# Three edits around a gate table: GpSimd's order, turned choices, and where the expert buffers lie

## The chip, the cores and the metric
One core of one Trainium2 chip runs the whole layer in one launch. The metric is the device time of that launch in microseconds, the median over several runs. All data are float32; a product that must keep float32 precision is made of three TensorE products of split operands (a high part that TensorE takes at full rate, and a low part, the rest).

## What is computed
A hybrid layer over 1024 tokens of width 1024: RMSNorm, one combined projection, a pooling mixer and a sliding-window attention, gated and projected back, and then a product-key expert layer (PEER) with 16384 single-neuron experts. The part that matters here:

```python
q = (ht @ w_q).reshape(T, PEER_HEADS, PEER_QDIM)
s1 = jnp.einsum('thd,kd->thk', q[..., :PEER_HALF], keys_1)
s2 = jnp.einsum('thd,kd->thk', q[..., PEER_HALF:], keys_2)
v1, i1 = lax.top_k(s1, PEER_TOPK)
v2, i2 = lax.top_k(s2, PEER_TOPK)
cand = (v1[..., :, None] + v2[..., None, :]).reshape(T, PEER_HEADS, -1)
vals, ci = lax.top_k(cand, PEER_TOPK)
gates = jax.nn.softmax(vals, axis=-1)
...
u = jnp.take(expert_down, eb, axis=0)
act = jax.nn.gelu(jnp.einsum('td,thkd->thk', hb, u))
y = jnp.einsum('thk,thkd->td', gb * act, jnp.take(expert_up, eb, axis=0))
```

Each token has 8 heads with 16 chosen experts each, every one named by two of 128 keys. After the expert layer come a residual add and a last RMSNorm.

## The kernel before, in words
The kernel has three blocks, one after the other, with a barrier of all engines between them: `mixer`, `gate_table`, `experts`. Each block gives every engine its own program, and the engines meet through semaphores; an engine works its list strictly in order.

**mixer** runs over two groups of 512 tokens. Its 58 weight tiles per group go through a ring of three buffers: SP loads a tile, ScalarE makes the high part `whi` (`tile_high`, L610), GpSimd the low part `wlo` (`tile_low`, L800), TensorE uses both. After the query projections (`pq`, 16 tiles, two per head) each head's choice is made by VectorE (`top_keys`, `top_pairs`: maxima, places, and at the end two tensors of `hits`, L1029) and by GpSimd (`choose(g, hd, 0)` and `choose(g, hd, 1)`, L825 and L829, which turn the hits into key numbers in `sel`). VectorE may overwrite `itopf` (L1013) for the next head only when GpSimd has counted `chosen` for this one. In the second group TensorE also computes 12 down tiles of the experts ahead (`PRE`), into scratch memory in HBM. For these it needs the transposed tokens of one block from the first group, the **lead**: SP loads them, ScalarE copies their high part (L770, after the eighth `ss` of the group), GpSimd subtracts to get the low part (L909, `lead_low`), and TensorE waits for `lead_low` before the precomputed tiles. GpSimd's own list in that stretch is: for each of eight heads `choose(.., 0)`, one weight tile, `choose(.., 1)`, two weight tiles; at head 0 the lead's low part stands between the first weight tile and `choose(.., 1)`.

**gate_table** makes, for the five blocks of tokens that are treated densely (640 tokens), a table of all 128 x 128 gates of each token. TensorE first turns the two choices and the gates of the five blocks (15 transposes, L1221), ScalarE copies an iota (L1235) and the turned columns `t_cols` (three copies, L1237). Then 160 quads of four tokens run through VectorE (one-hot comparison, L1255), GpSimd (times the gate, L1264), TensorE (product, L1228) and ScalarE (to the buffer `t_out`, L1244). SP writes a chunk of 16 quads to HBM (L1212, ten chunks of 4 MB, two halves of `t_out` by turns) and at the end waits for the last chunks to land (L1214), so the barrier waits too. At the block's start SP issues the first loads of the experts (`first_loads`): the first down and up tiles, indices, gates, five blocks of y, the final gain, and one row block each of h2 and x2.

**experts** runs over 64 pairs of 128 x 2 experts. For the dense tokens TensorE makes the activations from a down tile (L1512 to L1514, 58 pairs; the other six come from `PRE`), ScalarE the gelu (L1568), VectorE multiplies with the pair's gates from the table (L1700) and TensorE multiplies with the up tile (L1528 to L1530). ScalarE and GpSimd split every tile (L1551 and L1465 for down, L1557 and L1469 for up). TensorE's order is: both halves of pair 0's down product, then pair 1's down halves between the up products of pair 0. Beside this, the other three blocks of tokens are done by gathering: GpSimd issues 768 indirect loads of rows (L1458) into a ring `up` of eight buffers, and VectorE takes the dot product (L1652) or accumulates (L1664). GpSimd issues no gather before it has split the first half of pair 1's down tile. SP's list begins with the gates of pair 0 (`load_gates(0)`), the two halves of pair 1's down tile, its up tile, and the gates of pairs 1 and 2.

The buffers of `experts` are placed over the mixer's, from the end of `hT`/`hlo` on. In the kernel before, all buffers that are written only in `experts` lie first, over the gate table's own (`t_cols`, `hot`, `t_out`), and those that `first_loads` fills lie behind them.

Of the kernel before, what the change touches and what calls it, by code (L numbers as in the profile page):

```python
# [6 lines left out]
P = 128  # L7
# [110 lines left out]
def mixer(nc, io, scr):  # L118

    with ExitStack() as ctx:  # L120
# [30 lines left out]
        gate_all = place("gate", [P, ND, NSEL])  # L151
        end_choice = room + here()
# [39 lines left out]
        carry = place("carry", [P, NPOOL, PAD])  # L192

# [95 lines left out]
        pre_out = [sem(f"pre_out{i}") for i in range(2)]  # L289

# [307 lines left out]

        @block.scalar
        def _(act):  # L600
# [174 lines left out]
            for i in range(NPRE):  # L775
# [7 lines left out]
                if i == NPRE - RING - 1:  # L783
                    gates_exp(NG - 1)

        @block.gpsimd
        def _(pool):
# [66 lines left out]
            for g in range(NG):  # L854
# [309 lines left out]
    return {"const": const, "sel": sel_all, "gate": gate_all, "hT": hT, "hlo": hlo, "end_h": end_h, "end_choice": end_choice}  # L1164
# [4 lines left out]
QUADS = TC // 4  # L1169


def gate_table(nc, io, scr, kept, late):
# [3 lines left out]
    const, sel, gate = kept["const"], kept["sel"], kept["gate"]  # L1176
    with ExitStack() as ctx:
        taken = [kept["end_choice"]]

        def sb(name, shape, dt=F32):  # L1180
            at = taken[0]
            size = 4
            for n in shape[1:]:
                size *= n
            taken[0] += (size + 31) // 32 * 32
            assert taken[0] <= late["first_at"]
            return nc.alloc_sbuf_tensor_at(name, shape, dt, offset=at)

# [3 lines left out]
        cols = sb("t_cols", [P, 3, DT])  # L1192
        hot = sb("hot", [P, ROH, 2, 4, P])
        out = sb("t_out", [P, 2, NPAIR, 2, TC])
        banks = [ctx.enter_context(nc.psum_tensor(f"tbank{i}", [P, 512], F32)) for i in range(ROH)]
        tturn = ctx.enter_context(nc.psum_tensor("tturn", [P, 3 * ND + 1, P], F32))
        iota = tturn[:, 3 * ND]
# [4 lines left out]
        chunk_out = [sem(f"chunk_out{i}") for i in range(2)]  # L1202
# [4 lines left out]
        def _(sp):  # L1207
            late["first_loads"](sp)
            for c in range(NTC):
                sp.wait_ge(quad_kept, QUADS * (c + 1))  # L1210
                dst = scr["table"][:, :, c].rearrange("q p n -> p q n")
                sp.dma_start(dst, out[:, c % 2].rearrange("p q e t -> p q (e t)")).then_inc(chunk_out[c % 2], 16)  # L1212
# [35 lines left out]
        def _(dve):  # L1248
            dve.wait_ge(cols_ready, 3)
# [9 lines left out]
        def _(pool):  # L1259
            pool.wait_ge(cols_ready, 3)  # L1260
# [33 lines left out]
def places_of_experts(nc, io, scr, kept, ctx):  # L1294
# [16 lines left out]
    late["up"] = sb("up", [P, RU, D])  # L1311
    late["tdown_hi"], late["tdown_lo"] = sb("tdown_hi", [P, 2, D], F32R), sb("tdown_lo", [P, 2, D], F32R)
    late["tup_hi"], late["tup_lo"] = sb("tup_hi", [P, 2, 2, D], F32R), sb("tup_lo", [P, 2, 2, D], F32R)
    late["gates"] = sb("gates", [P, 2, NTC, 2, TC])
    late["w"] = sb("w", [P, 2, DT])
    late["w_hi"], late["w_lo"] = sb("w_hi", [P, 2, 2, DT], F32R), sb("w_lo", [P, 2, 2, DT], F32R)
    late["act"], late["stat"] = sb("e_act", [P, DB, NSEL]), sb("e_stat", [P, 5, ND])


    late["first_at"] = taken[0]  # L1320
# [519 lines left out]
```

## Time and profile before
| what | value |
| --- | --- |
| median of three runs | 3048.07 us (3045.82 to 3058.03) |
| profiled execution, its own time | 3049.72 us |
| its span | 3047.9 us |
| mean granted TensorE clock in it | 0.969 |
| busy: TensorE / VectorE / GpSimd / ScalarE | 2848.6 / 2341.2 / 2125.1 / 936.1 us |
| moved by DMA | 717.92 MB, mean 236 GB/s |

Times in the views are microseconds from the span's start. PE is TensorE's matmul, PEld its weight loads, DVE is VectorE, ACT is ScalarE, POOL is GpSimd, SPq is SP's DMA queue. A line of the timeline gives the start, the length, the engine, the line of the code, the operation, what it writes and reads, how many instructions are merged, and in brackets the idle time before it with what ended that.

### The profile page before, as it was taken

What the parts mean: (1) busy time and instruction counts of PE and PEld (TensorE: products, weight loads), DVE (VectorE), ACT (ScalarE), POOL (GpSimd) and SP (SyncE); (2) the same over time, 40 slices, a digit from 0 to 9 for tenths busy, and PEclk for the clock granted to TensorE, in tenths of its full rate; (3) what the DMA queues carried; (4) which work ended last, traced back from release to release, by engine and by line L of the source; (5) the groups of instructions that cost most, each with busy time, mean ns of one, the idle gap of its engine ahead of it and who ended that gap; (6) DMA issues with size and microseconds to landing.
All of it is one profiled execution on the core that took longest, in us unless ns stands there. A gap on an engine that the chain in (4) does not pass through costs nothing. (4 is left out here: it accounts for less than half of the span.)

```text
span 3047.9 us, 40168 instructions
## 1 busy us (share of the span) xinstructions
PE 2848.6 (93%) x15235; PEld 2480.3 (81%) x15235; DVE 2341.2 (77%) x4348; ACT 936.1 (31%) x1355; POOL 2125.1 (70%) x1552
## 2 busy tenths in 40 slices
PE   7999899999899799699999998999999989999996
PEld 6688777687679688689988997899899979988995
DVE  1332398346389899388998998899899979989998
ACT  4232433232332399322222222222222222222221
POOL 4334586348568799578887886888688858878883
PEclk9899999899899899899999999999999999999998
DMA  4112412122323388789998998899899979989996
GB/s 145 36 64 95 166 65 69 34 70 84 115 74 99 121 236 236 257 313 339 345 336 308 346 338 299 323 347 346 306 338 338 345 268 343 346 308 334 333 339 221
DMA packets 267568, 717.92 MB, mean 236 GB/s; under 512 B 20848, under 2 KB 104048, under 8 KB 267376
## 3 DMA queue, kind: packets, MB, share of 16 engines
q0 software_dynamic: 110912, 403.75, 35.6%
q1 hardware_dynamic: 156464, 311.61, 30.4%
q8 instruction: 121, 1.98, 0.3%
q14 instruction: 71, 0.58, 0.1%
HBM read 657.86 MB, written 57.41 MB: 235 GB/s over the span
## 5 line engine op out<-in xcount | busy, mean ns | idle before, releaser
L1512 PE MATMUL abank<-m_hT,tdown_hi 128*128 128x384 f32 (+1 forms) x1856 | 575.9, 310 | 29.9 <-POOL tdown_lo L1465 21.3
L1514 PE MATMUL abank<-m_hT,tdown_lo 128*128 128x384 f32 (+1 forms) x1856 | 576.2, 310 | 0.0
L1513 PE MATMUL abank<-m_hlo,tdown_hi 128*128 128x384 f32 (+1 forms) x1856 | 575.5, 310 | 0.0
L800 POOL TENSOR_TENSOR m_wlo<-m_raw,m_whi 128x1024 fp32r<-128x1024 f32 x128 | 309.4, 2425 | 376.5 <-ACT m_whi L610 373.4
L1528 PE MATMUL ybank<-tup_hi,w_hi 128*128 128x512 f32 x1280 | 510.2, 399 | 47.7 <-DVE e_y L1711 34.0
L1664 DVE SCALAR_TENSOR_TENSOR acc<-up,e_act,acc 128x1024 f32<-128x1024 f32 x381 | 489.6, 1285 | 68.0 <-DMA up<-in_up,e_idx 47.3
L1652 DVE CUSTOM_DVE_ANT_0 up<-up,acc 128x1024 f32<-128x1024 f32 x384 | 457.6, 1215 | 90.7 <-DMA up<-in_down,e_idx 89.5
L1529 PE MATMUL ybank<-tup_lo,w_hi 128*128 128x512 f32 x1280 | 509.0, 398 | 0.0
L1530 PE MATMUL ybank<-tup_hi,w_lo 128*128 128x512 f32 x1280 | 507.5, 397 | 0.0
L1458 POOL DMA_INDIRECT up<-in_up,e_idx x384 | 398.0, 1037 | 105.8 <-issue 86.8
L1458 POOL DMA_INDIRECT up<-in_down,e_idx x384 | 398.0, 1036 | 99.3 <-issue 81.9
L1711 DVE TENSOR_TENSOR e_y<-e_y,ybank 128x512 f32<-128x512 f32 x640 | 409.2, 678 | 6.2 <-PE ybank L1530 6.1
L1512 PEld LDWEIGHTS abank<-m_hT,tdown_hi 128*128 128x128 f32 x1856 | 354.0, 191 | 40.0 <-POOL tdown_lo L1465 21.5
L1465 POOL TENSOR_TENSOR tdown_lo<-e_tdown,tdown_hi 128x1024 fp32r<-128x1024 f32 x116 | 281.2, 2425 | 128.4 <-ACT tdown_hi L1551 126.9
L1513 PEld LDWEIGHTS abank<-m_hlo,tdown_hi 128*128 128x128 f32 x1856 | 353.7, 191 | 8.8
L1469 POOL TENSOR_TENSOR tup_lo<-e_tup,tup_hi 128x1024 fp32r<-128x1024 f32 x128 | 309.0, 2414 | 71.2 <-ACT tup_hi L1557 69.1
L1514 PEld LDWEIGHTS abank<-m_hT,tdown_lo 128*128 128x128 f32 x1856 | 353.5, 190 | 0.0
L1568 ACT ACTIVATE w<-abank 128x256 f32<-128x256 f32 x232 | 88.9, 435 | 852.0 <-PE abank L1514 852.0
L431 PE MATMUL bank<-m_hT,m_whi 128*128 128x512 f32 (+2 forms) x848 | 327.7, 386 | 19.2 <-POOL m_wlo L800 15.5
L1528 PEld LDWEIGHTS ybank<-tup_hi,w_hi 128*128 128x128 f32 x1280 | 245.2, 192 | 102.2 <-DVE e_y L1711 39.8
L432 PE MATMUL bank<-m_hlo,m_whi 128*128 128x512 f32 (+2 forms) x848 | 320.5, 378 | 0.0
L433 PE MATMUL bank<-m_hT,m_wlo 128*128 128x512 f32 (+2 forms) x848 | 320.4, 378 | 0.0
(225 smaller groups left out, 4721.1 us busy)
## 6 DMA issues: line engine op xcount, KB each, us to landing
e_tup<-in_up SPq DMA_DIRECT2D x128, 512.0 KB, 6.5
m_raw<-in_tiles SPq DMA_DIRECT2D x116, 512.0 KB, 3.3
e_tdown<-in_downT SPq DMA_DIRECT2D x116, 512.0 KB, 6.2
all_table<-t_out SPq DMA_DIRECT2D x10, 4096.0 KB, 16.3
gates<-all_table SPq DMA_DIRECT2D x64, 640.0 KB, 4.8
m_raw<-in_downT SPq DMA_DIRECT2D x12, 512.0 KB, 3.7
up<-in_down,e_idx POOLq DMA_INDIRECT x384, 6.8
up<-in_up,e_idx POOLq DMA_INDIRECT x384, 6.7
```

The source lines that it names most:

```text
L431: nc.tensor.matmul(out, a, c, start=first, stop=False)
L432: nc.tensor.matmul(out, a, d, start=False, stop=False)
L1458: nc.gpsimd.indirect_dma_start(up[:, n % RU], None, io["up" if kind == "up" else "down"], bass.IndirectOffsetOnAxis(idx[:, b, k:k + 1], 0) ...
L1512: nc.tensor.matmul(out, tdown_hi[:, q, at], h2T_hi[:, k, a:b], start=k == 0, stop=False)
L1513: nc.tensor.matmul(out, tdown_hi[:, q, at], h2T_lo[:, a:b, at], start=False, stop=False)
L1514: ins = nc.tensor.matmul(out, tdown_lo[:, q, at], h2T_hi[:, k, a:b], start=False, stop=k == KD - 1)
L1528: nc.tensor.matmul(out, w_hi[:, r, q, ts], tup_hi[:, r, q, ds], start=q == 0, stop=False)
L1529: nc.tensor.matmul(out, w_hi[:, r, q, ts], tup_lo[:, r, q, ds], start=False, stop=False)
L1530: ins = nc.tensor.matmul(out, w_lo[:, r, q, ts], tup_hi[:, r, q, ds], start=False, stop=q == 1)
L1652: nc.vector.tensor_tensor_reduce(out=src, in0=src, in1=h2_row[:], scale=1.0, scalar=0.0, op0=ALU.mult, op1=ALU.add, accum_out=act_of[:, b, ...
L1664: nc.vector.scalar_tensor_tensor(out=acc[:], in0=src, scalar=act_of[:, b, k:k + 1], in1=acc[:], op0=ALU.mult, op1=ALU.add).then_inc(row_us ...
L1711: nc.vector.tensor_tensor(part, part, ybank[n % 2 * 2 + i][:], ALU.add).then_inc(y_added, 1)
```

## The change
Three edits.

1. In GpSimd's list the lead's low part stands at head 2 instead of head 0.
2. The two choices are turned by TensorE at the end of `mixer` (ten transposes, after the last `chosen`), and ScalarE copies them there to `cols`; `gate_table` turns the gates alone. VectorE then waits only for the iota, GpSimd only for the one copy of the gates.
3. SP no longer waits for the last chunks at the end of `gate_table`. The buffers of `experts` that are needed at once lie where `t_out` is not; the ring `up` lies over the half of `t_out` that the even chunks use, and the second buffers of the double-buffered tiles with the final gain over the half of the odd ones. The last chunk goes out in two transfers, the first of them with pairs 0 to 7. Waits stand where a buffer or a chunk is first used: on SP before the gates of pair 0 (all chunks but the rest of the last) and before those of pair 1 (the rest), on GpSimd before the split that precedes the gathers (even chunks), on ScalarE before the second up tile's high part (odd chunks). Pair 1's down tile is loaded ahead of pair 0's gates, and the final gain is loaded after the gates of pair 2.

```diff
+            pe.wait_ge(lead_in, 64)
+            pe.wait_ge(pre_kept, NPRE)
+            pe.wait_ge(chosen, NG * PH)
+            for n in range(2 * ND):
+                ins = nc.tensor.transpose(banks[n // 4][:, n % 4 * P:(n % 4 + 1) * P], sel_all[:, n // ND, n % ND], ident)
+            ins.then_inc(sel_turned, 1)
...
+            act.wait_ge(sel_turned, 1)
+            flat = cols[:, 0:2].rearrange("p i n -> p (i n)")
+            for n in range(0, 2 * DT, 512):
+                size = min(512, 2 * DT - n)
+                nc.scalar.activation(flat[:, n:n + size], banks[n // 512][:, 0:size], ACT.Copy).then_inc(sel_kept, 1)
...
-                        if hd == 0:
+                        if hd == 2:
                             pool.wait_ge(lead_high, 1)
...
-            for i in range(2):
-                sp.wait_ge(chunk_out[i], 16 * (NTC // 2))
+                src = out[:, c % 2].rearrange("p q e t -> p q (e t)")
+                if c == NTC - 1:
+                    sp.dma_start(dst[:, 0:SOON], src[:, 0:SOON]).then_inc(first_out, 16)
+                    dst, src = dst[:, SOON:], src[:, SOON:]
+                sp.dma_start(dst, src).then_inc(chunk_out[c % 2], 16)
...
-            for i in range(3):
-                for t in range(ND):
-                    src = sel[:, i, t] if i < 2 else gate[:, t]
-                    ins = nc.tensor.transpose(tturn[:, i * ND + t], src, const[:, C_IDENT:C_IDENT + P])
+            for t in range(ND):
+                ins = nc.tensor.transpose(tturn[:, t], gate[:, t], const[:, C_IDENT:C_IDENT + P])
...
+            nc.scalar.activation(iota, const[:, C_IOTA:C_IOTA + P], ACT.Copy).then_inc(iota_ready, 1)
             act.wait_ge(turned, 1)
-            nc.scalar.activation(iota, const[:, C_IOTA:C_IOTA + P], ACT.Copy).then_inc(iota_ready, 1)
-            for i in range(3):
-                nc.scalar.activation(cols[:, i].rearrange("p (t c) -> p t c", t=ND), tturn[:, i * ND:(i + 1) * ND],
-                                     ACT.Copy).then_inc(cols_ready, 1)
+            nc.scalar.activation(cols[:, 2].rearrange("p (t c) -> p t c", t=ND), tturn[:], ACT.Copy).then_inc(cols_ready, 1)
...
-            dve.wait_ge(cols_ready, 3)
             dve.wait_ge(iota_ready, 1)
...
-            pool.wait_ge(cols_ready, 3)
+            pool.wait_ge(cols_ready, 1)
...
-            load_gates(0)
             for q in range(2):
                 load_tdown(1, q)
+            sp.wait_ge(chunk_out[0], 16 * (NTC // 2))
+            sp.wait_ge(chunk_out[1], 16 * (NTC // 2 - 1))
+            sp.wait_ge(first_out, 16)
+            load_gates(0)
             for q in range(2):
                 load_tup(1, q)
+            sp.wait_ge(chunk_out[1], 16 * (NTC // 2))
             load_gates(1)
             load_tdown(2, 0)
             load_gates(2)
+            sp.dma_start(gfin[:], io["gfin"]).then_inc(gfin_in, 16)
...
             pool.wait_ge(idx_in, 16)
+            pool.wait_ge(chunk_out[0], 16 * (NTC // 2))
             down_rest(1, 0)
...
+                if p == 1:
+                    act.wait_ge(chunk_out[1], 16 * (NTC // 2))
+                nc.scalar.activation(tup_hi[p % 2][:, q], tup[:, q], ACT.Copy).then_inc(up_high, 1)
```

The rest of the diff gives the buffers their new places and splits each double-buffered tile into two tensors; no instruction changes its size by it.

## Rows read from the trace of the kernel before
**Rows 1.** Windows; columns: length, busy PE, PEld, DVE, ACT, POOL, PEclk, DMA, GB/s.
```profile
930.00:1017.00 87.00, 85.08 (x567) 83.17 (x567) 85.52 (x441) 16.69 (x28) 69.31 (x51) 1.00 0.26 86
1042.60:1053.00 10.40, 10.38 (x65) 10.07 (x66) 9.44 (x9) 6.99 (x8) 8.46 (x9) 0.74 0.99 400
1225.90:1242.50 16.60, 0.00 (x0) 0.00 (x0) 0.00 (x0) 0.00 (x0) 0.00 (x0) 0.59 0.88 253
1400.00:3030.00 1630.00, 1579.96 (x8614) 1423.29 (x8612) 1473.55 (x1893) 391.30 (x570) 1267.56 (x930) 0.99 0.90 326
```
**Rows 2.** Timeline of POOL, 855 to 882 us, and its last instruction in the mixer.
```profile
860.76 2.41 POOL L800 TENSOR_TENSOR m_wlo<-m_raw,m_whi 128x1024 fp32r<-128x1024 f32 x1
873.55 2.40 POOL L909 TENSOR_TENSOR m_hlo<-m_x,m_hT 128x1024 fp32r<-128x1024 f32 x1 [10.37 <-ACT m_hT L770]
...
880.95 0.29 POOL L829 TENSOR_TENSOR m_sel<-m_hits 128x64 f32<-128x64 f32 x1
...
1033.53 0.29 POOL L829 TENSOR_TENSOR m_sel<-m_hits 128x64 f32<-128x64 f32 x1
```
**Rows 3.** Timeline of DVE at two heads of the second group.
```profile
867.73 0.19 DVE L1009 CAST m_spot<-m_ctop 128x64 f32<-128x64 uint32 x1
881.39 0.23 DVE L1013 CAST m_itopf<-m_itop 128x128 f32<-128x128 uint32 x1 [13.48 <-POOLq L833]
881.54 2.37 DVE L1016 CAST m_cijf<-m_cij 128x128 f32<-128x128 uint32 x1
...
950.67 2.39 DVE L1009 CAST m_spot<-m_ctop 128x64 f32<-128x64 uint32 x1
```
**Rows 4.** Timeline of all engines at the gate table's start.
```profile
1034.61 2.37 PE L1221 MATMUL tturn<-m_const,m_sel 128*128 128x128 f32 x10 [17.20 <-PEq L120]
1036.77 1.22 PE L1221 MATMUL tturn<-m_const,m_gate 128*128 128x128 f32 x5
1038.25 1.87 ACT L1237 ACTIVATE t_cols<-tturn 128x640 f32<-128x640 f32 x3
1041.53 4.36 POOL L1264 TENSOR_TENSOR hot<-hot,t_cols 128x512 f32<-128x512 f32 x4 [7.71 <-DVE hot L1255]
1042.62 2.72 PE L1228 MATMUL tbank<-hot 128*128 128x128 f32 x11 [4.62 <-POOL hot L1264]
```
**Rows 5.** Timeline of all engines at the gate table's end.
```profile
1204.45 21.39 ACT L1244 ACTIVATE t_out<-tbank 128x512 f32<-128x512 f32 x19
1207.82 18.40 SPq L1212 DMA_DIRECT2D all_table<-t_out  x2
1242.52 1.06 ACT L1551 ACTIVATE tdown_hi<-e_tdown 128x1024 fp32r<-128x1024 f32 x1 [16.69 <-PEq L1177]
```
**Rows 6.** DMA issues of the whole run: count, KB each, us to landing.
```profile
all_table<-t_out SPq DMA_DIRECT2D x10, 4096.0 KB, 16.3
gates<-all_table SPq DMA_DIRECT2D x64, 640.0 KB, 4.8
```
**Rows 7.** The same of 1034 to 1062 us alone: the experts' first loads.
```profile
e_tdown<-in_downT SPq DMA_DIRECT2D x2, 512.0 KB, 3.7
...
e_x<-all_x SPq DMA_DIRECT2D x1, 512.0 KB, 12.3
```
**Rows 8.** Timeline of all engines at the experts' start, 1255 to 1265 us.
```profile
1255.52 1.06 ACT L1551 ACTIVATE tdown_hi<-e_tdown 128x1024 fp32r<-128x1024 f32 x1
...
1256.09 0.82 DVE L1700 TENSOR_TENSOR w<-w,gates 128x640 f32<-128x640 f32 x1 [33.65 <-ACT w L1568]
...
1263.89 0.83 DVE L1700 TENSOR_TENSOR w<-w,gates 128x640 f32<-128x640 f32 x1 [6.98 <-ACT w L1568]
...
1264.01 0.35 PE L1512 MATMUL abank<-m_hT,tdown_hi 128*128 128x256 f32 x1 [0.95 <-ACT w L1568]
```
**Rows 9.** The page's costliest groups: the two that take gathered rows.
```profile
L1664 DVE SCALAR_TENSOR_TENSOR acc<-up,e_act,acc 128x1024 f32<-128x1024 f32 x381 | 489.6, 1285 | 68.0 <-DMA up<-in_up,e_idx 47.3
L1652 DVE CUSTOM_DVE_ANT_0 up<-up,acc 128x1024 f32<-128x1024 f32 x384 | 457.6, 1215 | 90.7 <-DMA up<-in_down,e_idx 89.5
```

More of the change, by code:

```diff
@@ L151, in mixer @@
         gate_all = place("gate", [P, ND, NSEL])
+        at_cols = here()
         end_choice = room + here()
@@ L192, in mixer @@
         carry = place("carry", [P, NPOOL, PAD])
+        cols = place("cols", [P, 3, DT], F32, at_cols)
         pre = place("pre", [P, 2, DT], F32, at_q)
@@ L1169 @@
 QUADS = TC // 4
+SOON = 8
 def gate_table(nc, io, scr, kept, late):
@@ L1175, in gate_table @@
     NQUAD = NTC * QUADS
-    const, sel, gate = kept["const"], kept["sel"], kept["gate"]
+    const, cols, gate = kept["const"], kept["cols"], kept["gate"]
+    chunk_out, first_out = late["chunk_out"], late["first_out"]
     with ExitStack() as ctx:
[L1178 to L1187, printed above, removed]
         def sem(name):
             return ctx.enter_context(nc.semaphore(name))
-        cols = sb("t_cols", [P, 3, DT])
-        hot = sb("hot", [P, ROH, 2, 4, P])
-        out = sb("t_out", [P, 2, NPAIR, 2, TC])
+        hot = nc.alloc_sbuf_tensor_at("hot", [P, ROH, 2, 4, P], F32, offset=kept["at_hot"])
+        assert kept["at_hot"] + ROH * 2 * 4 * P * 4 <= late["out_at"]
+        out = nc.alloc_sbuf_tensor_at("t_out", [P, 2, NPAIR, 2, TC], F32, offset=late["out_at"])
         banks = [ctx.enter_context(nc.psum_tensor(f"tbank{i}", [P, 512], F32)) for i in range(ROH)]
-        tturn = ctx.enter_context(nc.psum_tensor("tturn", [P, 3 * ND + 1, P], F32))
-        iota = tturn[:, 3 * ND]
+        tturn = ctx.enter_context(nc.psum_tensor("tturn", [P, ND, P], F32))
+        iota = ctx.enter_context(nc.psum_tensor("tiota", [P, P], F32))[:]
         turned, cols_ready, iota_ready = sem("t_turned"), sem("t_cols_ready"), sem("t_iota_ready")
@@ L1310, in places_of_experts @@
     late = {}
-    late["up"] = sb("up", [P, RU, D])
[L1312 to L1320, printed above, removed]
+    late["tdown_hi"], late["tdown_lo"] = sb("tdown_hi", [P, 2, D], F32R), sb("tdown_lo", [P, 2, D], F32R)
+    late["w"] = sb("w", [P, 2, DT])
+    late["act"], late["stat"] = sb("e_act", [P, DB, NSEL]), sb("e_stat", [P, 5, ND])
+    by_parity = ("gates", [P, NTC, 2, TC], F32), ("tup_hi", [P, 2, D], F32R), ("tup_lo", [P, 2, D], F32R), (
+        "w_hi", [P, 2, DT], F32R), ("w_lo", [P, 2, DT], F32R)
+    for name, shape, dt in by_parity:
+        late[name] = [sb(f"{name}0", shape, dt)]
+    late["out_at"] = taken[0]
+    late["up"] = sb("up", [P, RU, D])
+    for name, shape, dt in by_parity:
+        late[name] += [sb(f"{name}1", shape, dt)]
+    late["gfin"] = sb("gfin", [P, D])
+    assert taken[0] >= late["out_at"] + 4 * 2 * NPAIR * 2 * TC
     for name, shape, dt in (("idx", [P, DB, NSEL], I32), ("gate", [P, DB, NSEL], F32), ("x2", [P, D], F32), ("h2", [P, D], F32),
-                            ("gfin", [P, D], F32), ("tdown", [P, 2, D], F32), ("tup", [P, 2, D], F32), ("y", [P, ND, D], F32)):
+                            ("tdown", [P, 2, D], F32), ("tup", [P, 2, D], F32), ("y", [P, ND, D], F32)):
         late[name] = sb(f"e_{name}", shape, dt)
@@ L1325, in places_of_experts @@
         late[f"{name}_in"] = sem(f"e_{name}_in")
+    late["chunk_out"], late["first_out"] = [sem(f"chunk_out{i}") for i in range(2)], sem("first_out")
     for name in ("tdown", "tup"):
@@ L1358, in experts @@
         late[f"{n}_in"] for n in ("idx", "gate", "x2", "h2", "gfin", "y", "tdown", "tup"))
+    chunk_out, first_out = late["chunk_out"], late["first_out"]
     with ExitStack() as ctx:
@@ L1527, in up_product @@
                     for q in range(2):
[L1528 to L1530 removed]
+                        nc.tensor.matmul(out, w_hi[r][:, q, ts], tup_hi[r][:, q, ds], start=q == 0, stop=False)
+                        nc.tensor.matmul(out, w_hi[r][:, q, ts], tup_lo[r][:, q, ds], start=False, stop=False)
+                        ins = nc.tensor.matmul(out, w_lo[r][:, q, ts], tup_hi[r][:, q, ds], start=False, stop=q == 1)
                     ins.then_inc(y_ready, 1)
```

24 lines of the change are left out of this document (9 added, 15 removed).

## The prediction
> **What bounds the kernel now.** I read the stages first. The span of 3047.9 us falls into the mixer (to 1034 us), the gate table (to 1226) and the experts (to the end). The windows show what limits each. In 930 to 1017 us VectorE is busy 85.5 of 87 us and GpSimd 69.3, so VectorE's choosing paces the mixer's end. In 1225.9 to 1242.5 no engine does anything and only the DMA is busy. In 1400 to 3030 TensorE, VectorE and the DMA are all near full [rows 1]. An edit pays here if it moves the start of that long stage; nothing in the diff changes what a pair of experts costs.
>
> Next come the timelines at the places the diff touches. At head 0 of the second group GpSimd ends `tile_low` at 863.17, stands idle for 10.37 us until ScalarE has copied the lead's high part, makes the low part (2.40), and only then does the second half of `choose` for head 0, which ends at 881.24 [rows 2]. VectorE had been ready for head 1 at 867.92 and waited 13.48 us for exactly that [rows 3]. With VectorE the pacemaker, this wait goes straight into the mixer's end: GpSimd's last choice ends at 1033.82 [rows 2]. TensorE had then been idle for 17.2 us; after that the table starts in a fixed order, five blocks of turns each for two choices and the gates, ScalarE's copies, VectorE, GpSimd, first product at 1042.62, 8.80 us after the last choice [rows 4]. At the table's end ScalarE keeps its last quad at 1225.84, the last chunk is issued at once, and ScalarE's next instruction is at 1242.52, 16.69 us later [rows 5]: the time that 4 MB take to land, about 16 us [rows 6].
>
> **Term 1, the lead's low part.** Nothing is removed or added, one instruction moves two heads on. Without it the second half of head 0 follows at 863.2. In the trace of before that half takes 5.3 us (875.95 to 881.24 [rows 2]), so it ends near 868.6 to 868.8, and VectorE waits 0.9 us instead of 13.48: 12.6 us less. VectorE is next in line as the bound itself, so this stays. At head 2 the operand is long there, so GpSimd pays only the 2.40. It has room: 17.7 of 87 us idle in the stretch [rows 1]. TensorE waits for the low part before its precomputed tiles, but at head 2 GpSimd makes it just ahead of the weights of the first two of those tiles, which TensorE needs as well, so that wait is no later than one it has anyway. TensorE also had 17.2 us to spare at the end [rows 4].
>
> What the extra 2.40 us does to VectorE beside it is the unknown. The cast of line 1009 takes 0.19 us at 867.73, with GpSimd idle, and 2.39 at 950.67, beside GpSimd; the cast of line 1016 takes 2.37 at 881.54 [rows 3]. A VectorE cast thus sits out a GpSimd instruction. At head 2 the same crossing comes with GpSimd 2.4 us later in its work. Bounds: 0, if the cast meets a gap, and 2.4. The other way, head 1's cast may be spared its 2.2 us, as GpSimd now has gaps there while it waits for ScalarE's high parts. I take half of the 2.4, 1.2 us lost, and nothing for the other. **Term 1: 12.6 - 1.2 = 11.4 us, bounds 10.2 and 15.0** (12.6 + 2.4).
> The Trainium skill, page "SBUF — State Buffer", section "Who interferes with whom", speaks against the new place: of a VectorE cast and a GpSimd instruction that meet, the second "fully blocks". By it alone the loss is the whole 2.4 us and the forecast 1.2 us higher; the rows agree with the rule, and leave open only whether the two meet.
>
> **Term 2, choices turned at the mixer's end.** Ten of the fifteen turns and two thirds of the copies move ahead of the barrier, but they still start after the last choice; what is gained is only what no longer stands in line. From the last choice on: ten turns 2.37, copies of 1280 columns 1.25 (two thirds of 1.87), barrier 0.79 (1033.82 to 1034.61), five gate turns 1.22, one copy 0.62, GpSimd's product 1.09 (4.36 for four), in all 7.34, and some 0.4 us (an estimate) for five handovers: 7.8 against 8.80 [rows 4]. VectorE's first comparison and the iota copy now lie beside the gate turns. The added waits of TensorE and ScalarE have nothing behind them but the block's end; SP's and GpSimd's own lists there don't change. **Term 2: 1.0 us, bounds 0 and 1.5.** The table's 160 quads keep their pace.
>
> **Term 3, no wait for the last chunks.** SP issues the last chunk as two transfers (0.36 us each, the first of two issues inside 18.40 us ending at 1226.2 [rows 5]) and the barrier follows, so the experts start about 0.7 + 0.8 = 1.5 us after ScalarE's last quad instead of 16.7: **15.2 us**. It holds only if nothing that is needed early waits on the DMA. Call the block's start s (1242.5 before). The chunk still lands some 16 us after its issue, s + 15. The loads behind it on SP's queue come in turn: of fourteen loads issued in a row at the table's start the first two landed after 3.7 us and the last after 12.3 [rows 7]. At 400 GB/s [rows 1] a half megabyte takes 1.3 us, so the two halves of the next down tile land at s + 16.3 and s + 17.6, and the first pair's gates at s + 19.3.
> - Wanted: ScalarE split the first half at s + 13.0 and TensorE took it at s + 21.5 [rows 8]. Now 16.3 + 1.06 (ScalarE) + 2.4 (GpSimd, as the low part above) = s + 19.8: hidden, with 1.7 us left.
> - Wanted: VectorE multiplied the first gates at s + 13.6 (0.82 us) and the second half waited for TensorE until about s + 21.4 [rows 8]. Now the first half ends at s + 20.1: hidden, with 1.3 us left.
> - The gathers stand behind the first half's split on GpSimd and begin some 3.5 us late against s, but after two of them GpSimd must wait for the second half anyway, which TensorE sets. Only the first rows feel it.
> - The other added waits: GpSimd's on the even chunks, ahead of the gathers, is for a chunk issued 18 us earlier [rows 5], over by then. SP's for the first eight pairs is over before the loads behind it could go; that for the last chunk holds up the second pair's gates, wanted much later, and g_final, which moves behind them and is wanted after 256 rows. ScalarE's, ahead of the second up tile, comes at about s + 24, past s + 15.
> If each queued load kept a latency of its own (4.8 us for the gates [rows 6]), the gates would land near s + 22.4; their product, 0.82 us, would end at s + 23.2 and that of the second half at s + 24.0, where it ended at s + 22.2 before [rows 8], and 1.8 us would be lost. If the barrier is nearer 0.4 us and TensorE, with some 15 us less of idle time behind it, starts at its upper clock (0.59 was granted in the idle stretch [rows 1]), up to 2 us come on top. **Term 3: 15.2 us, bounds 13.4 and 17.2.** The placing of the buffers itself adds no instruction.
>
> **Sum.** 11.4 + 1.0 + 15.2 = 27.6 us. The profiled execution took 3049.72 us with a span of 3047.9, 1.65 above the median of 3048.07; its span would be 3020.3 and the median **3020.5 us** (-0.9%). The bounds give 23.6 to 33.7 us, 3014 to 3025; the three runs of before lie 12 us apart, so some 5 us go on each side.
>
> **Rivals.**
> *The queue takes the place of the wait.* If the loads behind the last chunk land too late for TensorE's second pair (15 us after s, plus far slower reads while the chunk drains), term 3 goes and 12.4 us stay: 3035.7. For it: SP's queue is served in turn [rows 7], and the margins are 1.7 and 1.3 us. Against it: to lose all of it the loads would have to be 15 us later than worked out. Chance 0.1.
> *GpSimd doesn't pass the gain on.* If at heads 0 to 2 it waits for ScalarE's high parts, which follow TensorE at its pace, or the shifted crossing comes back at every head, term 1 is lost and 16.2 us stay: 3031.9. For it: GpSimd's split of a weight tile can start only when ScalarE's half is there, and ScalarE's only when TensorE has left the buffer; against it: in 930 to 1017 us VectorE, not GpSimd, is at 98% [rows 1]. Chance 0.12; it lies on the 0.5% line, so half of it counts as faster.
> *Slower: the gathers.* VectorE's waits for gathered rows are 89.5 + 47.3 = 136.8 us [rows 9], with the DMA busy 0.90 of the stage [rows 1]. The ring `up` now lies where the table's even chunks were, the gathers start behind the last chunk, and the row stream stands 3.5 us differently against the pairs. If that made these waits grow by half, 68 us, the kernel would take 3089; from a fifth more (27.6 / 136.8) it decides. Against it: no row is gathered more or elsewhere in memory, and 10% of the DMA is free to catch up. Chance 0.04.
>
> **How the numbers follow.** Forecast 0.74, rivals 0.1, 0.12, 0.04. The likeliest case is 3020.5. The range, 3011 to 3035, takes in the bounds with the spread and the second rival; what it leaves out is the first and third rival and the tails. A measurement of this kernel can tell some 0.5% (15.2 us) from no change: faster 0.74 + 0.06 = 0.80, same 0.10 + 0.06 = 0.16, slower 0.04.
>
> **What would show it.** Right: VectorE's 13.5 us at line 1013 falls to about 1; the lead's low part runs near 905 us with no idle time before it; GpSimd's last choice ends near 1022; first table product 7.8 us after it; ScalarE's first split about 1.5 us after its last quad, and the second pair's down tile landing after the chunk with TensorE not waiting for it. Wrong: TensorE's second pair more than 22.5 us after the block's start (21.5 before [rows 8]), line 1009 longer at every head, or more waiting for rows after 1300 us.

## Result and profile after

The changed kernel takes **3023.87 us** (median of 4 runs, 3019.19 to 3025.55) against 3051.16 us for the kernel before in the same comparison (4 runs, 3045.82 to 3058.03): a ratio of 0.9906, interval 0.9892 to 0.992, or 27.3 us less. The forecast was 27.6 us less. It put the median at 3020.5 us, counted from 3048.07 for the kernel before; in this comparison both medians lie 3.1 to 3.4 us higher. The profiled execution of after took 3019.19 us with a span of 3017.4; the one of before had 3047.9, so these two spans are 30.5 us apart.

Windows of the changed kernel, columns as in [rows 1]:
```profile
930.00:1009.00 79.00, 76.66 (x510) 74.72 (x508) 77.76 (x406) 14.98 (x25) 64.93 (x49) 1.00 0.27 91
1033.70:1044.10 10.40, 10.35 (x72) 9.70 (x72) 9.89 (x10) 7.89 (x8) 9.23 (x9) 0.86 1.04 408
1216.00:1217.40 1.40, 0.00 (x0) 0.00 (x0) 0.00 (x0) 0.01 (x1) 0.00 (x0) 1.00 0.34 105
1400.00:3000.00 1600.00, 1550.79 (x8475) 1398.55 (x8474) 1441.73 (x1859) 386.52 (x562) 1245.10 (x914) 0.99 0.90 327
```
VectorE still paces the mixer's end (77.76 of 79 us) and the long stage is what it was: 97% TensorE, 90% VectorE, DMA 0.90. The idle stretch between table and experts has shrunk from 16.6 us to 1.4. In the table's first 10.4 us 72 matmuls fit where 65 did, at a granted clock of 0.86 where it was 0.74 [rows 1]. Both figures are means of TensorE's two levels: from the first product the clock stays at the lower one (0.50, 1.2 GHz) for 2.8 us here and for 5.4 us before, and at the upper one (1.00, 2.4 GHz) behind that.

GpSimd's timeline at heads 0 to 2 of the second group, and its last choice:
```profile
862.98 2.40 POOL L817 TENSOR_TENSOR m_wlo<-m_raw,m_whi 128x1024 fp32r<-128x1024 f32 x1
865.33 2.38 POOL L842 TENSOR_TENSOR m_hits<-m_hits,m_itopf 128x1024 f32<-128x1024 f32 x1
...
870.47 0.30 POOL L846 TENSOR_TENSOR m_sel<-m_hits 128x64 f32<-128x64 f32 x1
...
910.15 2.38 POOL L926 TENSOR_TENSOR m_hlo<-m_x,m_hT 128x1024 fp32r<-128x1024 f32 x1
912.49 2.40 POOL L842 TENSOR_TENSOR m_hits<-m_hits,m_itopf 128x1024 f32<-128x1024 f32 x1
...
1025.99 0.29 POOL L846 TENSOR_TENSOR m_sel<-m_hits 128x64 f32<-128x64 f32 x1
```
The second half of head 0 now follows the weight tile at once (before, 10.37 us idle and the lead stood between them [rows 2]). The lead's low part (line 926) runs at 910.15 with no idle time ahead of it.

VectorE's timeline beside it:
```profile
865.38 2.58 DVE L1015 TENSOR_TENSOR m_cand<-m_vtop 128x224 f32<-128x224 f32 x1
...
873.64 0.23 DVE L1030 CAST m_itopf<-m_itop 128x128 f32<-128x128 uint32 x1
...
874.55 2.28 DVE L1038 TENSOR_SCALAR m_spot<-m_cijf 128x64 f32<-128x64 f32 x1
...
889.99 0.38 DVE L1015 TENSOR_TENSOR m_cand<-m_vtop 128x224 f32<-128x224 f32 x1
...
912.54 2.60 DVE L1015 TENSOR_TENSOR m_cand<-m_vtop 128x224 f32<-128x224 f32 x1
```
The cast that waited 13.48 us [rows 3] (now line 1030) waits for nothing. At the head where the lead stands, line 1015 takes 2.60 us instead of the 0.38 it takes one head earlier: it started 0.05 us after GpSimd's product at 912.49 and ended 0.25 us after it.

The table's start, all engines:
```profile
1026.47 2.36 PE L608 MATMUL bank<-m_const,m_sel 128*128 128x128 f32 x10 [16.61 <-POOLq L850]
1028.87 1.36 ACT L801 ACTIVATE m_cols<-bank 128x512 f32<-128x512 f32 x3 [6.71 <-PE bank L608]
1030.54 1.30 PE L1228 MATMUL tturn<-m_const,m_gate 128*128 128x128 f32 x5 [1.71 <-PEq L120]
1031.88 0.70 ACT L1243 ACTIVATE m_cols<-tturn 128x640 f32<-128x640 f32 x1 [1.08 <-PE tturn L1228]
1032.66 4.03 POOL L1268 TENSOR_TENSOR hot<-hot,m_cols 128x512 f32<-128x512 f32 x4 [6.38 <-ACT m_cols L1243]
1033.75 11.51 PE L1235 MATMUL tbank<-hot 128*128 128x128 f32 x80 [1.91 <-POOL hot L1268]
```
From the last choice's end (1026.28) to the first table product are 7.47 us instead of 8.80 [rows 4]. TensorE stands still for 1.71 us between the two groups of turns and for 1.91 us ahead of the first product, where before it waited 4.62 us there.

The table's end and the experts' start, all engines:
```profile
1194.62 21.39 ACT L1249 ACTIVATE t_out<-tbank 128x512 f32<-128x512 f32 x19
1216.03 0.36 SPq L1221 DMA_DIRECT2D all_table<-t_out  x1
1216.43 0.58 SPq L1223 DMA_DIRECT2D all_table<-t_out  x1
...
1217.44 2.00 ACT L1569 ACTIVATE tdown_hi<-e_tdown 128x1024 fp32r<-128x1024 f32 x2 [1.43 <-PEq L1196]
...
1220.95 6.55 SPq L1409 DMA_DIRECT2D e_tdown<-in_downT  x2
1227.63 0.35 SPq L1422 DMA_DIRECT2D gates<-all_table  x1
...
1231.25 1.06 ACT L1569 ACTIVATE tdown_hi<-e_tdown 128x1024 fp32r<-128x1024 f32 x1 [0.70 <-DMA e_tdown<-in_downT]
...
1234.92 0.83 DVE L1720 TENSOR_TENSOR w<-w,gates 128x640 f32<-128x640 f32 x1 [22.31 <-DMA gates<-all_table]
...
1238.91 0.35 PE L1530 MATMUL abank<-m_hT,tdown_hi 128*128 128x256 f32 x1 [0.95 <-ACT w L1588]
```
ScalarE's first split comes 1.43 us after its last quad (16.69 before [rows 5]). Against that start, s = 1217.44, ScalarE waits 0.70 us for the next down tile at s + 13.8, VectorE's first product with gates moves from s + 13.6 to s + 17.5, and TensorE takes the second pair at s + 21.5 as before [rows 8].

DMA issues around the table's end (1195 to 1240 us: count, KB each, us to landing):
```profile
all_table<-t_out SPq DMA_DIRECT2D x1, 4096.0 KB, 13.9
all_table<-t_out SPq DMA_DIRECT2D x1, 3584.0 KB, 13.9
all_table<-t_out SPq DMA_DIRECT2D x1, 512.0 KB, 3.0
```
The rest of the last chunk lands at 1216.4 + 13.9 = 1230.3, s + 12.9.

The page's groups that take gathered rows:
```profile
L1684 DVE SCALAR_TENSOR_TENSOR acc<-up,e_act,acc 128x1024 f32<-128x1024 f32 x381 | 489.7, 1285 | 65.9 <-DMA up<-in_up,e_idx 43.4
L1672 DVE CUSTOM_DVE_ANT_0 up<-up,acc 128x1024 f32<-128x1024 f32 x384 | 457.0, 1215 | 97.8 <-DMA up<-in_down,e_idx 95.2
```
The waits for rows are 43.4 + 95.2 = 138.6 us, 1.8 more than the 136.8 of [rows 9].

**Where the 30.5 us between the spans lie**, by landmarks in both traces:

| stretch | before | after | gained |
|---|---|---|---|
| start to head 0's first product in GpSimd's choice, second group | 855.26 | 857.48 | -2.22 |
| from there to the last choice's end (term 1) | 178.56 | 168.80 | 9.76 |
| last choice's end to first table product (term 2) | 8.80 | 7.47 | 1.33 |
| first table product to last quad's end | 183.21 | 182.26 | 0.95 |
| last quad's end to the experts' first split (term 3) | 16.69 | 1.43 | 15.26 |
| first split to the end | 1805.38 | 1799.96 | 5.42 |

The first row is scatter: over the twelve profiled kernels of this study that start lies between 853.8 and 857.6 us. The last row is the question that the experiments take up first.

### The profile page after: what moved, and what is told of

It is laid out like the page before. It is cut to its first block, busy times and chain, and to the rows that moved or that the text cites. A ratio compares the mean times of both kernels' runs of the same rounds, so it can differ in the third digit from the quotient of the medians.

```text
span 3017.4 us, 40171 instructions
## 1 busy us (share of the span) xinstructions
PE 2844.6 (94%) x15235; PEld 2477.6 (82%) x15235; DVE 2336.3 (77%) x4348; ACT 937.1 (31%) x1356; POOL 2124.3 (70%) x1552
## 4 chain that ended last, share of the span: by engine, by line
PE 34%; DVE 8%; POOL 7%; DMA 6%; issue 3%; ACT 1%; DVEq 0%; SPq 0%; ACTq 0%
PE abank L1530 6%; PE abank L1532 6%; PE abank L1531 6%; PE ybank L1546 6%; PE ybank L1547 5%; PE ybank L1548 5%; POOL up L1475 3%; DVE acc L1684 3%; DMA up<-in_down,e_idx 3%; POOL tdown_lo L1482 2%; DMA up<-in_up,e_idx 2%; DVE up L1672 2%; DVE e_y L1731 1%; POOL tup_lo L1486 1%; DMA w<-all_pre 1%
## 5 line engine op out<-in xcount | busy, mean ns | idle before, releaser
L1684 DVE SCALAR_TENSOR_TENSOR acc<-up,e_act,acc 128x1024 f32<-128x1024 f32 x381 | 489.7, 1285 | 65.9 <-DMA up<-in_up,e_idx 43.4
L1672 DVE CUSTOM_DVE_ANT_0 up<-up,acc 128x1024 f32<-128x1024 f32 x384 | 457.0, 1215 | 97.8 <-DMA up<-in_down,e_idx 95.2
## 6 DMA issues: line engine op xcount, KB each, us to landing
all_table<-t_out SPq DMA_DIRECT2D x9, 4096.0 KB, 14.7
```

The lines of the kernel that those rows point to most:

```text
L1672: nc.vector.tensor_tensor_reduce(out=src, in0=src, in1=h2_row[:], scale=1.0, scalar=0.0, op0=ALU.mult, op1=ALU.add, accum_out=act_of[:, b, ...
L1684: nc.vector.scalar_tensor_tensor(out=acc[:], in0=src, scalar=act_of[:, b, k:k + 1], in1=acc[:], op0=ALU.mult, op1=ALU.add).then_inc(row_us ...
```

## Experiments

All comparisons with an interval stand against runs of the kernel before on the same chip. The first four kernels ran there together. Experiments 6 to 9 rest on one profiled execution of each kernel and are read by their stretches, not by their totals (3026.9 to 3029.2 us, and 3019.2 us with the lead at the end of head 0).

**1. The changed kernel again.** Is the shorter experts' stage (5.4 us) part of the change?

> The changed kernel once more, on the chip on which the next three run. Theory (the three terms add, the long stage is only moved): ratio to before 0.990 to 0.992; from ScalarE's first split of a down tile to the end of the span 1799 to 1808 us, scattered around the 1805.4 of before. Rival (the early start also shortens the experts' stage, as the 1800.0 of the first profile suggests): 1801 us or less again.

Measured: 3025.17 us (6 runs), before 3052.91 (14 runs), ratio 0.9903 (0.9887 to 0.992), 27.7 us less. In this profile the stage from the first split to the end took 1803.62 us; head 0 to the last choice 168.77, last choice to first product 7.48, last quad to first split 1.43. The three short stretches repeat within 0.03 us; the 5.4 us do not. Over the twelve profiled kernels, before and after included, this stage took 1799.9 to 1810.5 us with no order by the edits (1810.1 with the mixer's edit alone, 1799.9 in experiment 9, whose experts' block is the changed kernel's). So those 5.4 us are scatter, and the change is the three terms.

**2. The lead back at head 0.** Term 1 taken out of the changed kernel.
```diff
-                        if hd == 2:
+                        if hd == 0:
```


> The changed kernel with the lead's low part back at head 0. Theory (VectorE paces the mixer's end and passes the wait on): VectorE's wait at the cast of itopf is 13.5 us again, GpSimd's last choice ends 9 to 10 us later against its start of head 0, the time is 9.8 us above the changed kernel's (about 3033 where that takes 3023.5). Rival (GpSimd or TensorE would have bounded the mixer's end anyway): the last choice ends less than 3 us later.

Measured: 3034.74 us, ratio 0.9945 (0.9924 to 0.9966), 9.6 us above the changed kernel. Timeline of GpSimd, then the waits of 800 to 1035 us (total, times, longest):
```profile
874.49 2.40 POOL L926 TENSOR_TENSOR m_hlo<-m_x,m_hT 128x1024 fp32r<-128x1024 f32 x1 [10.37 <-ACT m_hT L782]
```
```profile
DVE m_itopf L1030 <- POOLq L850: 13.5, 1, 13.5
```
Both waits of before are back, and head 0 to the last choice is 178.59 us again. Term 1 is worth 9.6 to 9.8 us.

**3. The wait for the last chunks back.** Term 3 taken out.
```diff
                 sp.dma_start(dst, src).then_inc(chunk_out[c % 2], 16)
+            for i in range(2):
+                sp.wait_ge(chunk_out[i], 16 * (NTC // 2))
```


> The changed kernel with SP's wait for the last chunks back at the gate table's end; buffers, loads and the split chunk as changed. Theory (the wait is the whole of the third term): ScalarE's first split 16 us after its last quad instead of 1.4, the time 13 to 15 us above the changed kernel's (about 3038), as pair 1's loads then no longer stand behind a chunk. Rival (the queue gives most of it back, so removing the wait brought little): less than 6 us above.

Measured: 3038.12 us (9 runs), ratio 0.995 (0.9931 to 0.9969), 12.95 us above the changed kernel. ScalarE's timeline:
```profile
1204.92 7.81 ACT L1251 ACTIVATE t_out<-tbank 128x512 f32<-128x512 f32 x7
...
1227.05 2.00 ACT L1571 ACTIVATE tdown_hi<-e_tdown 128x1024 fp32r<-128x1024 f32 x2 [14.32 <-PEq L1196]
```
The wait returns as 14.32 us, not the 16.69 of before, so taking it away is worth 14.32 - 1.43 = 12.9 us here. The other 2.4 us of term 3 came with the rest of the edit, as a faster landing. The DMA issue of the last chunk's rest here, then of the whole last chunk in the kernel before:
```profile
all_table<-t_out SPq DMA_DIRECT2D x1, 3584.0 KB, 13.1
```
```profile
all_table<-t_out SPq DMA_DIRECT2D x1, 4096.0 KB, 15.9
```
Here the rest goes out 0.4 us behind the first part, so all has landed 13.5 us after the first issue, 2.4 us sooner than before. The other chunks point the same way: the median 4 MB chunk takes 14.7 or 14.8 us in the ten kernels with the new placing of `t_out`, and 16.3 [rows 6] and 16.1 in the two with the old one. Why a chunk lands sooner from there wasn't tried.

**4. The lead before head 0.** If the lead at head 2 costs VectorE 2.35 us, a place before the first head should save it. ScalarE copies the high part after the fourth sum instead of the eighth; GpSimd subtracts between the last two query tiles.
```diff
-                    if not more and n == 7:
+                    if not more and n == 3:
...
+                if g + 1 == NG:
+                    through("pq", 7)
+                    pool.wait_ge(lead_high, 1)
+                    nc.gpsimd.tensor_tensor(...).then_inc(lead_low, 1)
                 for hd in range(PH):
...
-                        if hd == 2:
-                            pool.wait_ge(lead_high, 1)
-                            nc.gpsimd.tensor_tensor(...).then_inc(lead_low, 1)
```


> The changed kernel with the lead made before head 0: ScalarE copies its high part after the fourth ss instead of the eighth, GpSimd makes the low part in the idle time of 4 us between two weight tiles, before any choice. Theory (beside a busy VectorE the 2.4 us of the lead cost VectorE 2.3 us through blocked instructions, and only there): from head 1's to head 7's first choice on GpSimd 132.6 us instead of 134.95, and the mixer ends 2.3 us earlier against head 0's start; the time 2 us lower, too little for the rounds to tell. Rival (the 2.3 us come from elsewhere, for example from head 0's later start or from the casts of head 1): 134 us or more.

Measured: 3029.94 us, ratio 0.9916 (0.9897 to 0.9935): not less than the changed kernel's 0.9903, the intervals overlap. GpSimd's timeline:
```profile
849.63 2.39 POOL L922 TENSOR_TENSOR m_hlo<-m_x,m_hT 128x1024 fp32r<-128x1024 f32 x1
...
857.37 3.30 POOL L842 TENSOR_TENSOR m_hits<-m_hits,m_itopf 128x1024 f32<-128x1024 f32 x1 [1.17 <-DVE m_hits L1047]
...
879.92 3.32 POOL L842 TENSOR_TENSOR m_hits<-m_hits,m_itopf 128x1024 f32<-128x1024 f32 x1 [3.26 <-DVE m_hits L1047]
...
1024.97 0.29 POOL L846 TENSOR_TENSOR m_sel<-m_hits 128x64 f32<-128x64 f32 x1
```
VectorE's timeline at head 0, here and then in the changed kernel:
```profile
834.85 0.87 DVE L996 MAX8 m_vtop<-m_s 128x8 f32<-128x128 f32 x4 [17.66 <-ACT m_s L771]
...
849.64 2.43 DVE L1026 TENSOR_SCALAR m_cij<-m_ctop 128x64 uint32<-128x64 uint32 x1
```
```profile
836.02 0.87 DVE L995 MAX8 m_vtop<-m_s 128x8 f32<-128x128 f32 x4 [17.65 <-ACT m_s L771]
...
850.80 0.18 DVE L1025 TENSOR_SCALAR m_cij<-m_ctop 128x64 uint32<-128x64 uint32 x1
```
The half of the expectation that was about head 2 held: from head 1 to head 7 are 132.81 us, as before the change (132.60) and unlike the changed kernel (134.89). But counted from head 0's first product the mixer ends only 0.9 us sooner, not 2.3, and even this is no gain, for here the lead moves that landmark itself. VectorE was already choosing for head 0 when the lead ran: beside it line 1026 takes 2.43 us instead of 0.18, and beside the weight tile behind it the two tensors of hits take 4.45 us instead of 2.36. Counted from VectorE's first maximum of head 0, which is ahead of the lead in both kernels, the last choice ends after 190.4 us here and after 190.3 in the changed kernel. So this place saves nothing; the expectation took it for one beside which VectorE has no work.

**5. Term 1 alone**, in the kernel before.
```diff
-                        if hd == 0:
+                        if hd == 2:
```


> The kernel before with the first edit alone: the lead's low part at head 2. Theory (terms add): from head 0's first choice to the last choice 168.8 us as in the changed kernel (178.6 before), table and experts as before, so 9.8 us below before, ratio 0.9968, close to what five rounds can tell. Rival (the edit pays only together with the others): 175 us or more.

Measured: 3043.35 us (12 runs) against 3053.89 (17 runs), ratio 0.9969 (0.9956 to 0.9982), 10.5 us less. Head 0 to the last choice takes 168.77 us; the table's start (8.59 us, 8.80 in the kernel before) and the wait at its end (16.69 us) are nearly or exactly as before. Term 1 is the same alone and beside the others.

**6. The same subtraction three times more.** Is the 2.35 us lost at head 2 a chance meeting, or the price of any GpSimd instruction there? The subtraction is repeated at heads 3, 4 and 5 into a spare buffer that nothing reads; this is added work.
```diff
+                        if hd in (3, 4, 5):
+                            nc.gpsimd.tensor_tensor(... spare[:], x[:, 0], hT[:, :, TT] ..., ALU.subtract)
```


> The changed kernel with the lead's subtraction repeated at heads 3, 4 and 5 into a spare buffer that nobody reads (extra work, same result). GpSimd idles 3.27 us per head there, and the copy takes 2.4. Theory (what GpSimd adds costs VectorE, whose instructions are blocked beside it, although GpSimd has room): each repeat costs 2.3 us, so from head 1's to head 7's first choice 134.9 + 3 x 2.3 = 141.8 us. Rival (GpSimd's idle time hides it, and the 2.3 us at head 2 had another cause): 135 us.

Measured: head 1 to head 7 takes 141.53 us, 6.6 more than with one. The four heads that carry a subtraction take 24.70, 24.68, 24.77 and 24.72 us from first product to first product; head 1, which carries none, takes 22.57. VectorE's timeline at two of them:
```profile
934.90 2.60 DVE L1019 TENSOR_TENSOR m_cand<-m_vtop 128x224 f32<-128x224 f32 x1
...
959.57 2.60 DVE L1019 TENSOR_TENSOR m_cand<-m_vtop 128x224 f32<-128x224 f32 x1
```
Line 1019 (1015 of the changed kernel) is the victim each time. Each instruction of 2.4 us costs the pacemaker 2.2, although GpSimd waits some 3 us for VectorE in such a head (3.27 and 3.16 us in the changed kernel's trace).

**7. The choices turned in the table again.** Term 2 taken out of the changed kernel: turns, copies and the iota copy go back to where they were.
```diff
-            for t in range(ND):
-                ins = nc.tensor.transpose(tturn[:, t], gate[:, t], ...)
+            for i in range(3):
+                for t in range(ND):
+                    src = sel[:, i, t] if i < 2 else gate[:, t]
+                    ins = nc.tensor.transpose(tturn[:, i * ND + t], src, ...)
```


> The changed kernel with the choices turned in the gate table again, as before the change. Theory (the second term is what leaves the line): from the last choice to the first table product 8.8 us instead of 7.5, and the 160 quads after that some 0.9 us longer (183.2 instead of 182.3), since TensorE comes to them from its idle time: 1.3 to 2.2 us in all. Rival (the order at the mixer's end gives nothing): 7.5 to 7.8 us.

Measured: last choice to first product 8.59 us (7.47 with the turns ahead), and the 160 quads take 183.14 us (182.26). The window of the table's first 10.4 us:
```profile
1033.00:1043.40 10.40, 10.38 (x66) 10.05 (x67) 9.51 (x9) 7.05 (x8) 8.53 (x9) 0.75 0.94 373
```
The clock starts at 0.75 again (0.86 with the turns ahead) and 66 matmuls fit instead of 72. Before its first product TensorE stands still for 4.62 us here and for 1.91 in the changed kernel. So against this kernel term 2 is 1.1 us of chain and 0.9 us of clock, 2.0 us. The chain repeats: 7.47 or 7.48 us in all nine kernels with the turns ahead. The clock does not. In eight of the nine the quads take 182.3 to 182.6 us; in the ninth, the kernel of experiment 4, they take 183.34, although TensorE's turns and its pause of 1.91 us are the same. Its first 10.4 us:
```profile
1032.70:1043.10 10.40, 10.35 (x65) 10.19 (x65) 8.98 (x9) 6.78 (x7) 8.19 (x8) 0.70 1.02 385
```
There the lower level lasted for 6.1 us from the first product, longer than with the turns in the table (5.2 us in the kernel of this experiment).

**8. The last chunk in one transfer.** What does the split that hands over eight pairs early bring?
```diff
-                if c == NTC - 1:
-                    sp.dma_start(dst[:, 0:SOON], src[:, 0:SOON]).then_inc(first_out, 16)
-                    dst, src = dst[:, SOON:], src[:, SOON:]
                 sp.dma_start(dst, src).then_inc(chunk_out[c % 2], 16)
```
The first pair's gates then wait for the whole chunk.

> The changed kernel with the last chunk in one transfer, and pair 0's gates loaded only when all of it has landed. Theory (SP's queue is served in turn, so the gates come after the rest of the chunk in any case): VectorE's first product with the gates 17.5 to 18.5 us after ScalarE's first split (17.5 in the changed kernel), TensorE's second pair still 21.5 us after it. Rival (the early eight pairs are what hides the wait): the first product 20 us or more after it, and TensorE's first up product later than 27 us.

Measured, ScalarE's timeline and then VectorE's:
```profile
1215.74 2.00 ACT L1564 ACTIVATE tdown_hi<-e_tdown 128x1024 fp32r<-128x1024 f32 x2 [0.81 <-PEq L1196]
```
```profile
1234.15 1.27 DVE L1715 TENSOR_TENSOR w<-w,gates 128x640 f32<-128x640 f32 x1 [22.61 <-DMA gates<-all_table]
```
The first product with gates comes 18.4 us after the first split (17.5 with the split chunk), TensorE's second pair 21.8 (21.5) and the first up product 26.6 (26.2). Over the nine kernels with the split chunk the second pair comes 21.5 to 22.5 us after the first split, so 0.3 us is within the scatter. One issue less brings the experts' start 0.6 us forward, so counted from the last quad the gates are multiplied 0.3 us later and TensorE takes its second pair 0.3 us earlier: handing over eight pairs early brings nothing that the end can feel. That the gates' place on SP's queue, behind chunk and down tiles, is what sets their landing fits this and is argued.

**9. The lead elsewhere within a head.** In one kernel it stands at head 2 behind the second half of the choice, in another at the end of head 0 behind both weight tiles.
```diff
+                        choose(g, hd, 1)
                         if hd == 2:
...
-                        choose(g, hd, 1)
                         tile_low(made[0] + 2)
```
```diff
-                        if hd == 2:
+                        choose(g, hd, 1)
+                        tile_low(made[0] + 2)
+                        if hd == 0:
...
-                        choose(g, hd, 1)
-                        tile_low(made[0] + 2)
```


> The changed kernel with the lead's low part still at head 2, but behind the second half of the choice instead of ahead of it, so that this half starts where it does at other heads. In the changed kernel VectorE's second sum for the candidates took 2.60 us there instead of 0.38, as GpSimd's product had begun 0.05 us before it. Theory (an extra GpSimd instruction always meets one of VectorE's between two heads): from head 2's to head 3's first choice 24.7 us as in the changed kernel, the loss at another instruction, a cast or one of the small sums. Rival (the 2.2 us are the luck of that one meeting): 22.5 us.

> The changed kernel with the lead's low part at the end of head 0, behind both weight tiles, where GpSimd idled 2.0 us before head 1's choice. Theory (an extra GpSimd instruction always meets one of VectorE's between two heads): from head 0's to head 1's first choice 23.5 us instead of 21.3, and 22.5 from head 2's to head 3's. Rival (the idle time hides it): 21.3 to 21.8 us, and then this place is the better one by some 2 us.

Measured: head 2 takes 24.75 us with the lead behind the second half; at the end of head 0 head 2 is back at 22.44 and head 0 to head 1 takes 23.46 instead of 21.32. VectorE's timeline of the one, then of the other:
```profile
915.51 2.40 DVE L1025 TENSOR_SCALAR m_cij<-m_ctop 128x64 uint32<-128x64 uint32 x1
917.83 2.42 DVE L1026 CAST m_spot<-m_ctop 128x64 f32<-128x64 uint32 x1
```
```profile
874.72 2.28 DVE L1038 TENSOR_SCALAR m_spot<-m_cijf 128x64 f32<-128x64 f32 x1
877.04 2.35 DVE L1040 TENSOR_TENSOR m_cijf<-m_cijf,m_spot 128x64 f32<-128x64 f32 x1
```
In the changed kernel's trace a head without the lead has one long instruction where the first timeline has two: line 1025 with 2.43 us, line 1026 behind it with 0.18. Likewise line 1038 takes 2.28 us there at head 1 and line 1040 behind it 0.22. So each place adds one blocked instruction to those that the head has anyway, for 2.1 to 2.3 us; only the victim differs.

No combination was run: what is left is 0.2 us (the lead at the end of head 0: 168.56 us from head 0 to the last choice instead of 168.80) and at most 0.6 us (one transfer), less than these comparisons can tell.

## Why the prediction was right, and where its terms were off

**Sum.** 27.6 us forecast; 9.76 + (1.33 + 0.95) + 15.26 = 27.3 in the landmarks, 27.3 and 27.7 in the two comparisons. The total is better than its parts: term 1 was forecast 1.6 us too large, term 2 1.3 too small. That these two nearly cancel is luck. The step from span to median did not hold: the profiled execution lies 4.7 us below the median of 3023.87, not 1.65 above it, as its long stage was one of the two shortest of the twelve.

**Term 1: 11.4 forecast, 9.8 measured, below its lower bound of 10.2.** The mechanism stands (experiments 2 and 5): the wait of 13.48 us goes and the low part runs at 910.15 with no idle time. Two sizes were off. "I take half of the 2.4" was the larger one: head 1 to head 7 grew from 132.60 to 134.95 us, 2.35 and not 1.2. The question the forecast left open, whether the cast and GpSimd's instruction meet, was the wrong one. Another VectorE instruction was hit (line 1015 and no cast), and experiments 6 and 9 show that the place doesn't matter: one more GpSimd instruction in a head, one more block of VectorE. The Trainium skill, page "SBUF — State Buffer", section "Who interferes with whom", states the whole block that the forecast halved, and in the same section names line 1015's case: a VectorE instruction with two inputs in SBUF contends with a GpSimd instruction that reads SBUF. The traces agree (0.38 us alone, 2.60 when it starts 0.05 us behind). That GpSimd's idle time doesn't shelter VectorE comes from experiment 6. The smaller size is "12.6 us less": head 0 to head 1 fell from 33.42 to 21.32, 12.1. The wait is gone wholly (13.48), but VectorE, no longer standing still, now meets GpSimd at lines 1015 (2.58), 1019 (1.26) and 1038 (2.28), where before it met it at two instructions, line 1016 (2.37 [rows 3]) and line 1018 (2.29).

**Term 2: 1.0 forecast, bounds 0 and 1.5; 2.3 measured** (2.0 against experiment 7). The chain of 7.8 us came out at 7.47. "The table's 160 quads keep their pace" failed: they took 0.95 us less. TensorE's pause before the first product fell from 4.62 to 1.91 us, and the granted clock of the first 10.4 us rose from 0.74 to 0.86. Before, the clock reached its upper level at the end of the fifteen turns, fell back during the pause, and rose again 5.4 us after the first product; in the changed kernel it stays at the lower level through turns and pause and rises after 2.8 us. Experiment 7 brings both old values back, but the kernel of experiment 4 had the short pause and a clock of 0.70. So the pause alone doesn't settle when the clock rises: 1.1 to 1.3 us of term 2 are shown for the edit, the other 0.9 came in eight of nine kernels and its cause stays open.

**Term 3: 15.2 forecast, 15.3 measured.** First split 1.43 us after the last quad, forecast 1.5: SP's two issues took 1.0 us and not 0.7, the barrier behind them 0.4 and not 0.8, so this sum too came out by two errors that cancel. TensorE's second pair was forecast to come at s + 21.5 as before, and it does. The landings behind it were forecast too late: the chunk for s + 15 lands at s + 12.9, the first half down tile for s + 16.3 is there by s + 13.8, the gates for s + 19.3 are multiplied at s + 17.5. So the margins of 1.7 and 1.3 us were larger than worked out, and neither the case in which each load keeps its own latency nor the upper clock at the start was needed. TensorE began the experts at its lower clock as before (0.51 granted in the first 6.6 us, 0.50 in the first 6.5 before).

**The rivals.** *The queue takes the place of the wait*: no. ScalarE waits 0.70 us for a load at the start, and the 22.31 us that VectorE waits for gates stand where it waited 33.65 before [rows 8]; TensorE waits for none. *GpSimd doesn't pass the gain on*: mostly no; head 0's gain arrives at the last choice but for the 2.35 us at head 2, and no later head is longer. *The gathers*: no; the waits for rows grew by 1.8 us of 136.8, where they spread from 128.5 to 153.3 us over the twelve kernels, and the stage after the first split didn't grow. The changed placing of `up` left no trace there that stands out of a scatter of ten us between executions of this stage. What sets that scatter was not tried.

**What would show it.** Forecast landmarks against measured: itopf's wait about 1 (none), the lead near 905 (910.15; 2.2 us of this are the second group's later start, the rest was misjudged), last choice near 1022 (1026.28, the same 2.2 and term 1's 1.6), first product 7.8 behind it (7.47), first split 1.5 (1.43). None of the signs of being wrong appeared beyond the scatter (the 1.8 us more of waiting for rows lie within it), but line 1009 (now 1026) was not the instruction to watch.

## What to carry to other kernels

An instruction that waits inside a strictly ordered engine list costs whatever is queued behind it; look for the pacemaker's longest wait, find the instruction in front of its releaser, and move that one back to where its operand is long there. Before counting the moved instruction as hidden in an engine's idle time, check whether VectorE is the pacemaker and the engine is GpSimd: here 2.4 us of GpSimd cost VectorE 2.1 to 2.4 us at each of the places tried within the heads, and the place ahead of the first head saved nothing, as VectorE was already at work there. A barrier that waits for a store can be replaced by waits at the readers, if the loads behind that store on the same queue still land before they are needed; work that out load by load from the block's start.

## What was not expected of the hardware

- A GpSimd instruction of 2.4 us makes some VectorE instruction of 0.18 to 0.38 us last 2.28 to 2.60 us, at every place that was tried, even though GpSimd idles about 3 us in the middle heads.
- SP itself was held while issuing: the two loads behind the last chunk took 6.55 us at SP, where the chunk's own two issues just before took 0.36 and 0.58. ScalarE's wait of 0.70 us for the first of these tiles is all that came of it.
- The median 4 MB chunk landed in 14.7 to 14.8 us with the buffer's new place (ten kernels) and in 16.1 to 16.3 with the old one (two), same bytes and same queue. The cause stays open.
- TensorE's granted clock over the table's first 10.4 us differs between kernels whose table is the same: 0.82 to 0.86 in eight kernels with the choices turned ahead and 0.70 in a ninth, 0.74 to 0.75 in the three that turn them in the table. Between 0.86 and 0.70 lie 1.1 us over the table. What sets it stays open.
